# A ring of expert weights with 21 places in place of 20, and a smaller descriptor area for the software DMA queue

## The diff under test

The ring gets a 21st place, an 8 KB tile behind the others. The descriptor area of the software DMA queue is set to 4096 bytes per partition, which before had the default of 16 KB. Five semaphores are folded into others or dropped. Loads of several places wait for them from the last to the first. The number of thirds that are loaded before the router is done stays 18.

```diff
-O_ROWS = O_NRM + 8 * KIB
+O_MORE = O_NRM + 8 * KIB
+O_ROWS = O_MORE + 8 * KIB
...
-PLACES = 20
+PLACES = 21
...
-        PLACE_AT = [*[O_RING + i * UNIT for i in range(12)], *[O_W + i * UNIT for i in range(8)]]
+        PLACE_AT = [*[O_RING + i * UNIT for i in range(12)], *[O_W + i * UNIT for i in range(PLACES - 12)]]
...
-                    for p, _ in whole:
+                    for p, _ in whole[::-1]:
                         if turn is not None or uses(b, turn, p, q):
                             sp.wait_ge(free[home(b, turn, p, q)], uses(b, turn, p, q))
...
-            assert PARTS * STATIC == PLACES - 2
+            assert PARTS * STATIC == PLACES - 3
...
-            nc.gpsimd.memset(ones, 1.0).then_inc(ones_ready, 1)
+            nc.gpsimd.memset(ones, 1.0).then_inc(consts_ready, 1)
...
-            pool.dma_start(at(O_ST, T * D), a["x"]).then_inc(s_xin, 16)
+            pool.dma_start(at(O_ST, T * D), a["x"]).then_inc(s_late, 16)
...
-            pe.wait_ge(nident_ready, 1)
+            pe.wait_ge(consts_ready, 2)
...
-            dve.wait_ge(s_xin, 16)
-            dve.wait_ge(s_late, 16)
+            dve.wait_ge(s_late, 32)
...
-            dve.wait_ge(iota_ready, 1)
+            dve.wait_ge(consts_ready, 3)
...
-            V.tensor_copy(rounds[:], turns[0:1, 2:3]).then_inc(rounds_ready, 1)
+            V.tensor_copy(rounds[:], turns[0:1, 2:3])
...
-    nc = _bacc.Bacc("TRN2", target_bir_lowering=False, num_devices=1)
+    nc = _bacc.Bacc("TRN2", target_bir_lowering=False, num_devices=1,
+                    dynamic_dma_scratch_size=4096)
```

More of the change, by code:

```diff
@@ L151, in build @@
         unit = [at(O_RING + i * UNIT, UNIT) for i in range(RING_U)]
-        PLACE_AT = [*[O_RING + i * UNIT for i in range(12)], *[O_W + i * UNIT for i in range(8)]]
+        PLACE_AT = [*[O_RING + i * UNIT for i in range(12)], *[O_W + i * UNIT for i in range(PLACES - 12)]]
         place = [at(o, UNIT) for o in PLACE_AT]
         assert len(place) == PLACES and UNIT == KD * 256 == 2 * D
-        assert PLACE_AT[15:] == [O_OH, O_Z, O_XS, O_HML, O_NRM] and PLACE_AT[9] == O_XT and PLACE_AT[11] + UNIT <= O_XBC
+        assert PLACE_AT[15:21] == [O_OH, O_Z, O_XS, O_HML, O_NRM, O_MORE] and PLACE_AT[9] == O_XT and PLACE_AT[11] + UNIT <= O_XBC
         hT = at(O_XT, KD, S)
@@ L298, in build @@
         s_ln2 = sem("s_ln2")
-        s_xin = sem("s_xin")
         s_out = sem("s_out")
@@ L344, in build @@
         sq_sum = sem("sq_sum")
-        ones_ready = sem("ones_ready")
+        consts_ready = sem("consts_ready")
         ss_root = sem("ss_root")
@@ L355, in build @@
         h_part0 = sem("h_part0")
-        nident_ready = sem("nident_ready")
         rest_ready = sem("rest_ready")
@@ L366, in build @@
         rank_ready = sem("rank_ready")
-        rounds_ready = sem("rounds_ready")
-        iota_ready = sem("iota_ready")
         gate_parts = sem("gate_parts")
@@ L703, in _ @@
             pool.wait_ge(rows_masked, 4 * FAMS)
-            nc.gpsimd.tensor_scalar(nidentb, identb[:], -1.0, None, ALU.mult).then_inc(nident_ready, 1)
+            nc.gpsimd.tensor_scalar(nidentb, identb[:], -1.0, None, ALU.mult).then_inc(consts_ready, 1)
             pool.wait_ge(ssm_ready, G)
@@ L713, in _ @@
             nc.gpsimd.iota(iota, [[1, M]], base=1, channel_multiplier=0,
-                           allow_small_or_imprecise_dtypes=True).then_inc(iota_ready, 1)
+                           allow_small_or_imprecise_dtypes=True).then_inc(consts_ready, 1)
             halves = [slice(0, 512), slice(512, D)]
@@ L945, in _ @@
                 if k == SQUARES_AFTER:
-                    pe.wait_ge(ones_ready, 1)
+                    pe.wait_ge(consts_ready, 1)
                     pe.wait_ge(sq_sum, G)
```

## The program it belongs to

```python
def _layer(x, ...):
    proj = jnp.einsum('bsd,de->bse', x, w_in)
    ...
    mix = jnp.einsum('bse,ed->bsd', jnp.concatenate([y_ml, y_ssm], axis=-1), w_out)
    h = _layer_norm(ALPHA * x + mix, ln1_g, ln1_b)
    ffn = _moe(h.reshape(Bb * S, D), w_router, router_bias, w_exp_gate, w_exp_up, w_exp_down,
               w_sh_gate, w_sh_up, w_sh_down).reshape(Bb, S, D)
    return _layer_norm(ALPHA * h + ffn, ln2_g, ln2_b)

def _moe(...):
    ...
    def body(y, blk):                      # one block of tokens of one expert e
        tok, gate, e = blk
        xb = x2d[tok]
        h = jax.nn.silu(xb @ w_gate[e]) * (xb @ w_up[e])
        out = (h @ w_down[e]) * gate[:, None].astype(x2d.dtype)
        return y.at[tok].add(out), None
```

## Baseline

| | before |
|---|---|
| device time, median of 3 runs (us) | 752.5 (751.97 to 754.15) |
| time of the profiled execution (us) | 751.37 |
| its span in the trace (us) | 749.6 |
| TensorE busy | 713.9 us, 95% |
| VectorE / ScalarE / GpSimd busy (us) | 261.5 / 164.9 / 48.0 |
| bytes moved by DMA | 250.98 MB, mean 335 GB/s |
| the hardware queue q1 | 28240 packets, 240.77 MB |
| the software queue q0 | 2432 packets, 8.44 MB |
| TensorE idle before L1159 (gate and up matmuls), waiting for expert weights | 10.3 us |
| chain of waits, by engine | PE 72%, DMA 10%, DVE 9%, SPq 6% |
| issues of expert weights | 80 of 1024 KB, 25 of 2048 KB, 18 of 3072 KB, 12 of 512 KB, 8 of 256 KB |

### Profiler output for the unedited kernel

How to read it: one execution, slowest core, us unless ns; L and a number is a source line. 1 busy time by engine, 2 the same in 40 slices (tenths; PEclk the granted TensorE clock), 3 DMA queues, 4 the chain that set the end, 5 groups by cost and what they waited for, 6 DMA issues and landing times.

```text
span 749.6 us, 11162 instructions
## 1 busy us (share of the span) xinstructions
PE 713.9 (95%) x4514; PEld 416.1 (56%) x4514; DVE 261.5 (35%) x639; ACT 164.9 (22%) x345; POOL 48.0 (6%) x66
## 2 busy tenths in 40 slices
PE   7999999999999999999999999999995999999993
PEld 6888887888854455454444445444451444444441
DVE  3401699667756184221122121122220212112225
ACT  1010423407940052121111121011210111211111
POOL 0120120320320021000000000000000000000000
PEclk9999999999999999999999999999997999999998
DMA  8963544545294558999999999999999999999994
GB/s 329 408 210 136 185 153 168 187 151 183 104 417 160 217 219 317 420 393 397 424 426 423 430 421 436 425 428 421 435 428 430 426 424 425 425 420 424 418 394 155
DMA packets 31378, 250.98 MB, mean 335 GB/s; under 512 B 3936, under 2 KB 6768, under 8 KB 10976
## 3 DMA queue, kind: packets, MB, share of 16 engines
q1 hardware_dynamic: 28240, 240.77, 78.7%
q0 software_dynamic: 2432, 8.44, 3.3%
q10 hardware_dynamic: 656, 1.05, 0.4%
HBM read 249.27 MB, written 1.11 MB: 334 GB/s over the span
## 4 chain that ended last, share of the span: by engine, by line
PE 72%; DMA 10%; DVE 9%; SPq 6%; issue 1%; ACT 1%; ACTq 0%; DVEq 0%
PE bank L1159 20%; PE bank L788 16%; DMA arena<-in_we_dram 9%; PE bank L1217 9%; PE bank L931 7%; PE bank L1078 7%; DVE arena L1542 5%; PE bank L1098 5%; SPq L610 2%; SPq L602 2%; SPq L600 2%; PE bank L902 1%; PE bank L868 1%; SPq L588 1%; PE bank L1201 1%
## 5 line engine op out<-in xcount | busy, mean ns | idle before, releaser
L1159 PE MATMUL bank<-arena 128*64 128x512 f32 (+2 forms) x1056 | 198.9, 605 | 10.3 <-DMA arena<-in_we_dram 10.3
L788 PE MATMUL bank<-arena 128*128 128x256 f32 x768 | 167.7, 379 | 0.0
L788 PEld LDWEIGHTS bank<-arena 128*128 128x128 f32 x768 | 145.6, 190 | 20.5 <-issue 0.4
L1159 PEld LDWEIGHTS bank<-arena 128*64 128x64 f32 (+2 forms) x1056 | 57.9, 128 | 108.1 <-issue 105.2
L1217 PE MATMUL bank<-arena 128*64 128x512 f32 (+2 forms) x528 | 91.7, 584 | 3.4 <-DMA arena<-in_we_dram 2.0
L1078 PEld LDWEIGHTS bank<-onehotb,h_part 128*128 128x128 bf16 x1248 | 69.9, 98 | 20.4 <-issue 19.4
L1078 PE MATMUL bank<-onehotb,h_part 128*128 128x128 bf16 x1248 | 74.3, 219 | 0.9 <-DVE onehotb L1773 0.9
L1861 DVE TENSOR_TENSOR y_lo<-bank,y_hi 128x512 fp32r<-128x512 f32 (+1 forms) x51 | 34.7, 681 | 101.9 <-ACT y_hi L1452 75.4
L1838 DVE TENSOR_REDUCE arena<-bank 64x1 f32<-64x3 f32 (+1 forms) x64 | 10.1, 158 | 167.3 <-PE bank L1177 166.8
L1217 PEld LDWEIGHTS bank<-arena 128*64 128x64 f32 (+1 forms) x528 | 26.5, 124 | 55.8 <-issue 46.2
L931 PE MATMUL bank<-arena 128*128 128x512 f32 x128 | 55.3, 592 | 0.0
(11 more groups left out here) (271 smaller groups left out, 450.8 us busy)
## 6 DMA issues: line engine op xcount, KB each, us to landing
arena<-in_we_dram SPq DMA_DIRECT2D x80, 1024.0 KB, 12.7
arena<-in_we_dram SPq DMA_DIRECT2D x18, 3072.0 KB, 26.4
arena<-in_we_dram SPq DMA_DIRECT2D x25, 2048.0 KB, 23.6
arena<-in_wc_dram SPq DMA_DIRECT2D x15, 1024.0 KB, 11.3
arena<-in_wn_dram SPq DMA_DIRECT2D x8, 1024.0 KB, 4.7
arena<-in_wo_dram SPq DMA_DIRECT2D x8, 1024.0 KB, 4.7
arena<-in_we_dram SPq DMA_DIRECT2D x12, 512.0 KB, 18.2
arena<-decay_rows POOLq DMA_DIRECT2D x5, 1024.0 KB, 7.1
```

Of the source, the lines that this page charges most:

```text
L788: mm = nc.tensor.matmul(bank[n % 2][:, j * S:(j + 1) * S], wk, xk, start=(k == 0), stop=(k == KD - 1))
L1159: mm = nc.tensor.matmul(bank[0][rows[q], :], hc[v][:, k, rows[q]], place[at_q[part][q]][:, c:c + 512], start=(k == 0), stop=(k == KD - 1))
```

## Measured

The kernel needs nearly the same time, 0.37% less.

The changed kernel takes 751.06 us (median of 11 runs, 748.26 to 751.55), the kernel before 753.22 us (11 runs, 751.44 to 754.66). The ratio is 0.9963 with a 95% interval of 0.995 to 0.9976: 2.8 us faster, with 1.8 to 3.8 us as the interval. (The two medians differ by 2.2 us; gains and losses in us in this text are the ratio's distance from 1, times 753 us.)

What follows compares the result with a forecast made beforehand. The prediction took the stream of expert weights from 290 us on as the bound. From 752.5 us it took off 0.7 us for fewer, larger DMAs and a deeper queue at the end: 751.8 us, range 748.5 to 754.5 us.

Steps and rivals of the forecast that it cites:

- What bounds the kernel: From 290 us to the end: the stream of expert weights, with DMA engines busy all the time, sets the end.
- They join a queue that is never empty: Expert part: issues waiting at 681 us go out earlier but should not make the stream end sooner.
- the place's 2.5 us: Weight ring: one place is 1.05 MB, 2.5 us at 427 GB/s, won only if filled before the stream is saturated.
- the deeper queue: Last 15 us, 375 against 427 GB/s: 1.8 us at most; with fewer, larger DMAs 0 to 1.5 us.
- the issue at 681.8 us: Chain of waits near the end: TensorE's matmul at 676 us frees a place, the weight queue follows at 681.8 us.
- Fewer cuts and a better rate at the end: Weight loads: fewer, larger DMAs and a deeper queue at the end give 0 to 1.5 us, 0.7 us in the sum.
- The count of the cut loads of three thirds: At the ring's end: four of 22 loads of three thirds, and three of 28 pairs, were cut before.
- The shared semaphores, the wait order and the smaller area: Semaphores and wait order cost nothing on the chain; the smaller area was only a risk, with no term in the sum.
- The strongest way to a slower end: Decay-row loads: smaller descriptor area holds up the software queue, expert part starts later, 756 us; slower by over 0.3%: 0.16.

## Looking back

### Why the prediction was right in direction and too small in size

**The main cause.** The change is 2.8 us faster (ratio 0.9963, interval 0.995 to 0.9976) because the 21st place lets the weight queue keep one more load of 1.05 MB in flight while the ring is full. Between 316 and 352 us the kernel before moved 391 GB/s and the changed one 420 GB/s; over 36 us that is 1.04 MB, one place, or 2.4 us at 427 GB/s. Two more kernels with 20 places had 398 and 394 GB/s in that window, another with 21 had 421. With the place alone taken back the kernel took 753.5 us, 1.0006 of before; with 21 places and the loads cut as in a ring of 20 it took 750.8 us, 0.9967. Why the rate falls is an inference from two things seen together: the queue's waits for a free place, and a gap that grows as places are taken away.

**What bounds the kernel: right.** The prediction said that the stream of expert weights sets the end from 290 us on. In every kernel, with 18 to 21 places, the chain of waits goes through a last landing of weights, and a stream that is 2.3 us shorter goes with a kernel that is 2.8 us faster (interval 1.8 to 3.8).

**"They join a queue that is never empty": the step that failed.** The prediction took the DMA share of 0.99 to 1.03 in windows of 15 to 100 us as proof that the DMA engines are busy all the time from 290 us on, and so sized the place's 2.5 us as not to be won. None of its windows lay between 310 and 400 us. There the kernel before moved 403 GB/s (310 to 330 us) and 414 GB/s (330 to 400 us), at a share of 1.00, against 427 GB/s later. From 289 to 352 us its weight queue waited eleven times for TensorE to free a place, and the rate fell to 354 GB/s in a window of 4 us, at a share of 0.96. The bytes after 290 us did stay the same, as the prediction said. But the place needn't be filled before the stream starts: it is filled right after the router's list (seven loads go out in a row in place of six), which is before the stream runs short, and that is enough.

At the end of the kernel, where the prediction judged the deeper queue, the step holds, 417 and 375 GB/s before and after, though one reading in it is off: the issue at 681.8 us is not the one that waits for the matmul at 676 us but the fifth after it. The first goes out at 678.9 us, right after that matmul, and in the changed kernel at 678.0 us.

The measured size of the place's term is 2.3 us in the traces, where the prediction had 0. The Trainium skill ("Perfetto Trace Analysis", Identifying the Most-Contended Engine) calls the occupancy of the 16 DMA engines misleading and uses HBM utilization, which is the rate moved against the peak, in its place; this trace agrees, with a share of 0.98 beside a rate 7% low. The Trainium skill ("Perfetto Trace Analysis", Optimization Strategy) has it that gaps that repeat on the engine which should be saturated can mean too little memory for the next tile; that is what rings of 19, 20 and 21 places show, with streams of 451.5, 446.5 and 444.2 us.

**Fewer cuts and a better rate at the end, 0.7 us: wrong.** The 0.7 us that the prediction did put in its sum were for larger DMAs and a deeper queue at the end. The cuts went (18 loads of three thirds became 22, 864 packets fewer) and brought nothing: with the cuts put back under 21 places the kernel took 750.8 us, and the gain stayed. The count of the cut loads of three thirds, four, is right; that of the loads of two is not, as the kernel's code makes 24 of them and not 28, of which three were cut before and two still are. The rate from 720 to 735 us is 375 GB/s before and after.

**The shared semaphores, the wait order and the smaller area: right.** With all of them but without the place the ratio is 1.0006 (0.999 to 1.0023), with the area alone 0.9993 (0.9977 to 1.0009). The strongest way to a slower end, a held-up software queue, didn't come: the decay rows' issue stays at 0.74 us in the median. The Trainium skill ("SBUF — State Buffer", SBUF size: 192, 224, or 256?) lists 16 KiB per partition for the area of DMA descriptors; here 4 KB served the 2432 packets of this queue as well.

**The time.** 751.8 us were forecast from a start of 752.5 us, and the measured 751.06 us lie inside the range. That they lie so near is in part luck: over more runs the kernel before measured 753.22 us, and a step of 2.8 us from 752.5 us would have ended at 749.7 us. The step itself is 2.8 us (by the ratio) where 0.7 us were forecast, and the 0.7 us were put on two terms that gave nothing, while the place's own term was put at nothing. The likeliest outcome, within 0.3%, with 0.54, did not come; the one that came, faster by over 0.3%, had 0.30, with an interval (0.995 to 0.9976) that reaches over that border.

**What hid the gain in the profiles.** The profiled executions differ by 0.2 us in span, because the changed kernel's stream began 2.1 us later. About 0.9 us of that was there already at the end of the output projection, and 1.3 us came from a TensorE clock that fell in the gather after the router's last waits. The same 30 matmuls, before and then after (timeline: start us, us, line, operation):

```profile
283.73 1.85 PE L1078 MATMUL bank<-onehotb,h_part 128*128 128x128 bf16 x30
```

```profile
284.80 3.17 PE L1075 MATMUL bank<-onehotb,h_part 128*128 128x128 bf16 x30
```

From 284 to 288 us the granted clock was 1.00 before and 0.57 after. The change doesn't force it: the kernel with 19 places, built from the changed one, shows 1.00 and 1.85 us there. But the clock fell in the other four kernels that hold the shared semaphores (to 0.57, 0.61, 0.73 and 0.59) and in neither of the two without them, with one profiled execution of each, so whether the change makes the fall likelier stays open. It doesn't touch the main cause: the kernel with the place alone taken back had the fall as well (0.61, 3.02 us), and still took 753.5 us against 751.06 us.

### What to carry to other kernels

Whether a stream is saturated is read from its rate in windows of a few us against its best rate, and from the issuing queue's own waits; a DMA share near 1.00 can hide a gap of a whole buffer, as that of 0.98 over 36 us did here, with 391 GB/s where 420 were to be had. A further buffer in a ring is worth its bytes over the bandwidth only where the queue waits for a free one and the engines then run short, and that can happen early even if the consumer starves late: here the gap from 316 us on was paid for at 736 us, as the stream had no slack after it to catch up in. The value is not linear. By the ratios to the kernel before, the 21st place brought 2.8 us, the 20th 4.4 us against 19, and the 19th 14.1 us against 18 (18.5 - 4.4). Between 18 and 19 something else sets in, and what it is was not shown.

### What the runs showed of the hardware

Between 284 and 287 us the granted TensorE clock fell to about half (0.50 to 0.63, where 0.5 is 1.2 of 2.4 GHz) in four profiled executions and stayed at 1.00 in three, at the same place of nearly the same program. TensorE had done its small routing matmuls before it, with a wait of 0.92 us for the one-hot table, in the kernel before, where the clock stayed, as in the changed kernel, where it fell. The cost was 1.3 us for 30 matmuls (3.17 against 1.85 us). What decides which of the two an execution gets was not settled.
